# A loop on TensorE over the middle levels of a triangular inverse, and token products joined two by two

### What does this kernel compute?

```python
def step(S, inp):
    r_t, w_t, k_t, v_t, a_t, b_t = inp
    sa = jnp.einsum('bhij,bhj->bhi', S, a_t)
    S = S * w_t[:, :, None, :] + sa[..., None] * b_t[:, :, None, :] + v_t[..., None] * k_t[:, :, None, :]
    return S, jnp.einsum('bhij,bhj->bhi', S, r_t)

S_T, ys = lax.scan(step, s0.astype(jnp.float32),
                   (tm(rh), tm(decay), tm(kh), tm(vh), tm(-kk), tm(kk * ah)))
```

### Which lines change?

`levels_loop` runs levels 0 to 3 of the inverse as one loop of four passes on TensorE, with its waits computed from the loop's register; `head_slot` 0 sets its first instruction at the first slot of a fetch block. The products that were placed between the groups move out of it: k, with b, ahead of the loop; akt and rkt behind it; rbt to where xt is made. `two_grams` makes two of them at once: xt with rbt (same left operand, b) and akt with rkt (k), since a and r lie side by side, so that one matmul has 128 columns where two had 64. Even heads of both go to one pair of banks, odd heads to another, and VectorE masks each in halves. The banks of v, ta, b and k change: all four are now in pair 1. The first level's p0 groups follow v, with ta between them.

```diff
-    for u in range(UNITS):
-        if u == 0:
-            put(1, "abt", 0)
-            put(0, "x", 0)
-            put(3, "xt", 0)
+    def next_grams(u):
+        put(1, "abt", u)
+        put(1, "x", u)
+        put(0, "xt", u)
+        put(3, "rbt", u)
...
         put(1, "v", u)
+        put(2, "p0", u, 0, 0)
         put(1, "ta", u)
-        put(2, "p0", u, 0, 0)
-        put(3, "b", u)
         put(2, "p0", u, 0, 1)
+        put(1, "b", u)
+        put(1, "k", u)
...
+        put(0, "akt", u)
+        put(3, "rkt", u)
...
+            def two_grams(even, odd, lhs, u):
+
+                bufs = [into(even, u), into(odd, u)]
+                for h0 in range(0, NH, 2):
+                    for h, q in feature_to_row(h0):
+                        t0, f, o = u * P + 64 * q, feat_of(h), (h // 2) * 128
+                        out = bufs[h % 2][row_of(h, q), o:o + 128].rearrange("p (x t) -> p x t", x=2)
+                        last = mm(out, lhs[f, h // 2, t0:t0 + 64], t_ar[f, :, h // 2, t0:t0 + 64],
+                                  start=True, stop=True)
+                        if (h, q) == (NH - 1, 1):
+                            out_of((odd, u), last)
+                out_of((even, u), last)
...
+            def levels_loop(u):
+
+                def emptied_by(i, key, back=0):
+                    b, n = PAIR_FILL[key]
+                    pe.wait_ge(pair_emptied[b], i * 4 + 2 * (n - back))
+
+                pe.wait_ge(xt_ready, u + 1)
+                with nc.Fori(0, len(LEVELS_P) - 1, engines=[mybir.EngineType.PE],
+                             head_slot={mybir.EngineType.PE: 0}) as i:
+                    for g in range(2):
+                        emptied_by(i, ("p0", u, 0, g))
+                        emptied_by(i, ("p2", u, 0, g), 2)
+                        emptied_by(i, ("p1", u, 0, g), 1)
+                        pe.sem_inc(level_begun)
+                        inverse_rows(wide(pair("p1", u, 0, g)), g)
+                        emptied_by(i, ("p2", u, 0, g), 1)
+                        pe.sem_inc(level_begun)
+                        inverse_columns(wide(pair("p2", u, 0, g)), g, pair_filled[1])
+                        emptied_by(i, ("p1", u, 0, g))
+                        emptied_by(i, ("p0", u, 1, g), 1)
+                        pe.wait_ge(al_ready, i * 2 + (5 * u + 1) * 2 + g + 1)
+                        pe.sem_inc(level_begun)
+                        off_diagonal(wide(pair("p0", u, 1, g)), g)
...
             gram_rows("abt", t_b, t_a, 0, True)
             gram_rows("x", t_a, t_b, 0, True)
-            gram_rows("xt", t_b, t_a, 0)
+            two_grams("xt", "rbt", t_b, 0)
             for u in range(UNITS):
                 turned_rows("v", t_v, u)
-                turned_rows("ta", t_a, u)
-                off_diagonal(u, 0, 0)
+                pe.wait_ge(x_ready, u + 1)
+                for g in range(2):
+                    pe.wait_ge(al_ready, 5 * u * 2 + g + 1)
+                    off_diagonal(into("p0", u, 0, g), g)
+                    if g == 0:
+                        turned_rows("ta", t_a, u)
                 turned_rows("b", t_b, u)
-                off_diagonal(u, 0, 1)
-                for x in range(len(LEVELS_P) - 1):
-                    for g in range(2):
-                        inverse_rows(u, x, g)
-                        inverse_columns(u, x, g)
-                        off_diagonal(u, x + 1, g)
-                        if g == 0:
-                            if x == 0:
-                                turned_rows("k", t_k, u)
-                            elif x == 1:
-                                gram_rows("akt", t_k, t_a, u)
-                            elif x == 2:
-                                gram_rows("rbt", t_b, t_r, u)
-                            else:
-                                gram_rows("rkt", t_k, t_r, u)
+                turned_rows("k", t_k, u)
+                levels_loop(u)
+                two_grams("akt", "rkt", t_k, u)
+                for g in range(2):
+                    emptied_pair(pe, "p0", u, 4, g)
+                    emptied_pair(pe, "p2", u, 3, g)
+                    inverse_columns(into("p2", u, 4, g), g, pair_filled[1 + g])
...
+            def first_columns(u):
+                masked_of_two(XT, M_UP, 0, "xt", "rbt", u)
+                first_of_two(dve, "xt", "rbt", u)
+                dve.tensor_tensor(heads64(XT), heads64(XT), eye64, ALU.add).then_inc(xt_ready, 1)
+                masked_of_two(RBT, M_INCL, 1, "xt", "rbt", u)
...
-                    if x == 1:
-                        masked_halves(AKT, M_STRICT, "akt", u)
-                    elif x == 2:
-                        masked_halves(RBT, M_INCL, "rbt", u)
-                    elif x == 3:
-                        masked_halves(RKT, M_INCL, "rkt", u)
+                masked_of_two(AKT, M_STRICT, 0, "akt", "rkt", u)
                 add_group(XT, "p2", u, 4, 0)
                 add_group(XT, "p2", u, 4, 1)
+                masked_of_two(RKT, M_INCL, 1, "akt", "rkt", u)
```

More of the change, by code:

```diff
@@ L178, in put @@
         table[key] = (b, count[b])
+    def next_grams(u):
[3 more added lines that the diff above has]
+        put(3, "rbt", u)
+    next_grams(0)
     for u in range(UNITS):
-        if u == 0:
-            put(1, "abt", 0)
-            put(0, "x", 0)
-            put(3, "xt", 0)
         put(1, "v", u)
+        put(2, "p0", u, 0, 0)
         put(1, "ta", u)
-        put(2, "p0", u, 0, 0)
-        put(3, "b", u)
         put(2, "p0", u, 0, 1)
+        put(1, "b", u)
+        put(1, "k", u)
         for x in range(len(LEVELS_P) - 1):
@@ L194, in pair_fills @@
                 put(2, "p0", u, x + 1, g)
-                if g == 0:
-                    put(3, ("k", "akt", "rbt", "rkt")[x], u)
-        put(0, "w0", u)
+        put(0, "akt", u)
+        put(3, "rkt", u)
         put(1, "p2", u, 4, 0)
         put(2, "p2", u, 4, 1)
+        put(1, "w0", u)
         put(3, "state", u)
@@ L204, in pair_fills @@
         if u + 1 < UNITS:
-            put(1, "abt", u + 1)
-            put(1, "x", u + 1)
-            put(3, "xt", u + 1)
+            next_grams(u + 1)
     return table, tuple(count)
@@ L461, in emptied_pair, with first_of_two @@
             engine.wait_ge(pair_emptied[b], 2 * n)
+        level_begun = sem("level_begun")
+        def first_of_two(engine, *names):
+            *names, u = names
+            for name in names:
+                b, n = PAIR_FILL[name, u]
+                engine.wait_ge(pair_emptied[b], 2 * (n - 1) + 1)
         def two_banks(ap):
@@ L1054, in gram_rows, with off_diagonal @@
                 out_of((name, u), last)
[L1056 to L1059, removed]
-                else:
-                    pe.wait_ge(x_ready, u + 1)
-                buf = into("p0", u, x, g)
+            def two_grams(even, odd, lhs, u):
[9 more added lines that the diff above has]
+                out_of((even, u), last)
+            def off_diagonal(buf, g):
                 for h0 in range(8 * g, 8 * g + 8, 2):
@@ L1066, in off_diagonal, with inverse_rows @@
                         last = mm(buf[row_of(h, q), co], AL[r, co], X_[r, co], start=True, stop=True)
[L1067 to L1075, removed]
+                last.then_inc(pair_filled[2], 1)
+            def inverse_rows(buf, g):
                 for h0 in range(8 * g, 8 * g + 8, 2):
@@ L1079, in inverse_rows, with inverse_columns @@
                         last = mm(buf[half_of(q), co], XT[r, co], PP[r, co], start=True, stop=True)
[L1080 to L1086, removed]
+                last.then_inc(pair_filled[0], 1)
+            def inverse_columns(buf, g, filled_now):
                 for h0 in range(8 * g, 8 * g + 8, 2):
@@ L1090, in inverse_columns @@
                         last = mm(buf[r, co], PP[r, co], XT[r, co], start=True, stop=True)
-                out_of(("p2", u, x, g), last)
+                last.then_inc(filled_now, 1)
+            def levels_loop(u):
[19 more added lines that the diff above has]
+                        off_diagonal(wide(pair("p0", u, 1, g)), g)
             def both_chunks(name, u, parts, order, where):
@@ L1102, in _, with by_chunk @@
             gram_rows("x", t_a, t_b, 0, True)
-            gram_rows("xt", t_b, t_a, 0)
+            two_grams("xt", "rbt", t_b, 0)
             for u in range(UNITS):
                 turned_rows("v", t_v, u)
-                turned_rows("ta", t_a, u)
-                off_diagonal(u, 0, 0)
-                turned_rows("b", t_b, u)
-                off_diagonal(u, 0, 1)
-                for x in range(len(LEVELS_P) - 1):
-                    for g in range(2):
-                        inverse_rows(u, x, g)
-                        inverse_columns(u, x, g)
-                        off_diagonal(u, x + 1, g)
-                        if g == 0:
-                            if x == 0:
-                                turned_rows("k", t_k, u)
-                            elif x == 1:
```

(38 more changed lines are left out.)

### What did one profiled run look like?

How to read it: one execution, slowest core, us unless ns; L and a number is a source line. 1 busy time by engine, 2 the same in 40 slices (tenths; PEclk the granted TensorE clock), 3 DMA queues, 4 the chain that set the end, 5 groups by cost and what they waited for, 6 DMA issues and landing times.

```text
span 2856.0 us, 61038 instructions
## 1 busy us (share of the span) xinstructions
PE 2606.3 (91%) x25633; PEld 2356.9 (83%) x25633; DVE 1743.4 (61%) x3012; ACT 1139.2 (40%) x2194; POOL 355.8 (12%) x372
## 2 busy tenths in 40 slices
PE   6999969997777899999998988999998889899997
PEld 6999966776677646899997878999985568899997
DVE  6787966166444352777785126878745443678786
ACT  5454522133222101545451055444527762545453
POOL 3000000001221111100002120000008850100000
PEclk9999989999999657999998999999999997999999
DMA  5222320111000000222236522332322010132232
GB/s 197 94 88 91 109 79 16 59 62 44 4 5 5 35 30 30 89 91 86 89 125 151 137 78 72 108 101 89 103 71 68 22 46 30 63 101 81 93 112 72
DMA packets 46098, 215.85 MB, mean 76 GB/s; under 512 B 6256, under 2 KB 6384, under 8 KB 30096
## 3 DMA queue, kind: packets, MB, share of 16 engines
q1 hardware_dynamic: 37152, 174.34, 18.0%
q0 software_dynamic: 8720, 38.28, 4.6%
HBM read 202.49 MB, written 12.17 MB: 75 GB/s over the span
## 4 chain that ended last, share of the span: by engine, by line
PE 79%; DVE 6%; issue 5%; POOL 4%; ACT 4%; DMA 1%; POOLq 0%; SPq 0%; DVEq 0%; ACTq 0%
PE banks L729 28%; PE banks L690 20%; PE banks L864 7%; PE banks L943 4%; POOL arena L2970 1%; PE banks L1090 1%; PE banks L1273 1%; DVE ring_l L2149 1%; PE banks L1098 1%; PE banks L1052 1%; PE banks L1066 1%; DMA raw<-in_w_in 1%; PE banks L1300 1%; PE banks L895 1%; DVE rr L2206 1%
## 5 line engine op out<-in xcount | busy, mean ns | idle before, releaser
L729 PE MATMUL banks<-xop_h,ring_h 128*128 128x272 f32 x2296 | 662.8, 289 | 18.5 <-ACT banks L1739 7.3
L729 PE MATMUL banks<-xop_l,ring_h 128*128 128x272 f32 x2296 | 661.0, 288 | 0.0
L729 PE MATMUL banks<-xop_h,ring_l 128*128 128x272 f32 x2296 | 659.8, 287 | 0.0
L729 PEld LDWEIGHTS banks<-xop_h,ring_h 128*128 128x128 f32 x2296 | 433.3, 189 | 22.2 <-issue 5.9
L729 PEld LDWEIGHTS banks<-xop_h,ring_l 128*128 128x128 f32 x2296 | 433.1, 189 | 0.0
L729 PEld LDWEIGHTS banks<-xop_l,ring_h 128*128 128x128 f32 x2296 | 432.3, 188 | 0.0
L690 PE MATMUL banks<-hh,wh 128*128 128x272 f32 x1408 | 292.1, 289 | 1.1 <-DVE arena L2330 1.1
L690 PE MATMUL banks<-hl,wh 128*128 128x272 f32 x1408 | 291.1, 288 | 0.0
L690 PE MATMUL banks<-hh,wl 128*128 128x272 f32 x1408 | 289.0, 286 | 0.0
L1580 ACT ACTIVATE ring_h<-arena 128x512 fp32r<-128x512 f32 x328 | 205.9, 628 | 157.7 <-PE banks L729 56.5
L2149 DVE TENSOR_TENSOR ring_l<-arena,ring_h 128x512 fp32r<-128x512 f32 x328 | 224.9, 686 | 4.3 <-ACT ring_h L1580 3.0
(11 more groups left out here) (369 smaller groups left out, 4379.8 us busy)
## 6 DMA issues: line engine op xcount, KB each, us to landing
raw<-in_w_in SPq DMA_DIRECT2D x88, 1024.0 KB, 4.9
raw<-in_w_out SPq DMA_DIRECT2D x96, 384.0 KB, 3.1
raw<-in_w_out SPq DMA_DIRECT2D x32, 256.0 KB, 2.6
raw<-in_w_rk SPq DMA_DIRECT2D x8, 1024.0 KB, 5.0
arena<-in_pages_c POOLq DMA_DIRECT2D x32, 256.0 KB, 7.0
raw<-in_w_kv SPq DMA_DIRECT2D x6, 1024.0 KB, 5.0
raw<-in_w_v SPq DMA_DIRECT2D x4, 1024.0 KB, 4.8
raw<-in_w_o SPq DMA_DIRECT2D x4, 1024.0 KB, 4.9
```

The costliest lines, as they stand in the source:

```text
L729: ins = mm(pst[:, bank, 0:HALF], wt[:, w], x, start=first, stop=last, skip_group_check=True)
```

### How fast was the old version?

| | |
|---|---|
| time, median of 3 | 2869.67 us (2868.24 to 2871.89) |
| profiled execution | 2857.65 us, span 2856.0 us |
| TensorE matmul busy | 2606.3 us, 91% |
| TensorE weight load busy | 2356.9 us, 83% |
| VectorE busy | 1743.4 us, 61% |
| ScalarE busy | 1139.2 us, 40% |
| mean granted TensorE clock | 0.947 |

### Faster or slower?

Run time stayed within half a per cent, down by 0.37%.

The changed kernel took 2858.27 us (median of 13 runs, 2855.28 to 2863.71), the kernel before 2869.60 us beside it (13 runs, 2860.37 to 2871.89). The ratio is 0.9963, with a 95% interval of 0.9954 to 0.9971: 0.37% faster, where 0.93% was forecast.

What follows compares the result with a forecast made beforehand. TensorE's supply of instructions was taken to bound the WKV section. Stalls gone (7 to 8 us) plus 1.5, less 1.5 and about 1, net about 6.5 us a block, 26 in all: 2843 us, range 2824 to 2868.

Steps and rivals of the forecast that it cites:

- TensorE is held up by the supply of instructions: WKV section: TensorE stalls 1.0 to 1.4 us after every 126 matmul records, about 12 us a block, awaiting instructions, not data.
- A body that starts on a block boundary stays loaded: Levels loop: if the 192-record body, run four times, stays loaded, three passes need no new code.
- 7 to 8 of the 12 us of stalls a unit go: WKV section, each token block: the loop removes 7 to 8 us of about 12 us of TensorE issue stalls.
- The supply can run ahead during the loop: Levels loop: while three passes need no new code, instructions for what follows can be supplied ahead; no separate size given.
- The joined products are worth 1.5 us a unit, the chain of copies costs as much: Each block: 128 fewer records gain about 1.5 us; v, ta, b and k sharing one bank pair add 1.5 us of waits.
- Waits on registers and the branch cost about 1 us a unit: Levels loop: register arithmetic for waits, the branch and lost filler between levels take about 1 us a block.
- The other side: each backward branch fetches the body again: Levels loop: refetching adds 1.4 to 1.9 us per pass, register waits cost as much; about 2880 us; slower given 0.11.

### Why the direction was right and the size wrong

The forecast was 26 us faster, 2843 us; the kernel became 11.3 us faster, 2858.3 us, inside the range given.

**The main cause.** The loop's gain was real, and a large part of it was given back at the loop's entry. To stand at slot 0 the loop's head needs empty slots between the end of k and the next block of instructions. Ahead of unit 1's loop that block held 17 matmul records of work, where about 126 fill one, and TensorE waited for the block behind it: 3.72, 3.53 and 3.28 us of idle time in units 1 to 3, where unit 0, with some 24 slots left empty by the traces' counts, has 0.43 us. After the idle stretch the granted clock was 0.50 to 0.51, the lower of its two levels, and the first pass took 6.7 to 6.9 us instead of 5.06. Together that is about 5 us a unit, 14 us in three units (idle time 3.72 + 3.53 + 3.28 less 3 times 0.43 is 9.2 us; the first passes are 1.9, 1.7 and 1.6 us long of 5.06, another 5.2 us). With the heads of units 1 and 2 at other slots, and nothing else altered, these two idle times were 0.42 and 0.30 us, and the kernel took 2843.7 us beside 2863.3 for the kernel before; with b in another bank pair as well, 9.8 us less than the changed kernel on the same chip. The entry is not the whole miss: with the heads moved the ratio was 0.9936, some 18 us of the 26, with a first pass of 6.6 us left in unit 3 and waits for other engines of 21.2 us in the section, which had been 10.1 before the change.

Step by step:

- *TensorE is held up by the supply of instructions.* Right. Before, it stood still after every 126 or 127 matmul records in the levels of unit 1, for 0.6 to 1.4 us (the forecast read 1.0 to 1.4 from two of these stalls). With the four passes written out in the new order such stalls came back and the gain went: ratio 0.9995, against 0.9963 with the loop. The Trainium skill, page "Runtime: NRT & Kernel Launch", section "Instruction fetch mechanics", says that instructions come in blocks of 256 and that the next is fetched while the current one runs; 126 matmul records and as many weight loads, 252 instructions between two stalls, agree with that. It also says that the crossing is mostly hidden; here a stall of 0.6 to 1.4 us stood at it, and the measurement decides.
- *A body that starts on a block boundary stays loaded.* The passes after the first had no such stall, at 5.06 us each in unit 1. That the boundary is needed did not show: with no slot named, the later passes of unit 1 took 5.1 us too, and those of unit 0, where the body lay on three blocks by the count of records, 4.92, 4.82 and 4.49 us.
- *7 to 8 of the 12 us of stalls a unit go.* This step failed: 4.9 us a unit went, as TensorE's idle time for no named reason fell from 47.8 to 28.3 us in the WKV section of the trace. 10.5 us of the 28.3 stand ahead of the loops of units 1 to 3; without them 7.5 us a unit would have gone, with the joined products' share in it. The entry had no price in the sum: the empty slots were not counted as instructions to be supplied, nor the clock behind the idle stretch. The stretch ahead of the loop grew from 7.7 to 15.3 us in unit 1; the levels shrank from 29.8 to 21.7, with 256 records of k, akt, rbt and rkt moved out of them.
- *The supply can run ahead during the loop.* It did so for about a block only, by an estimate from the stalls. Three passes that needed no new code lasted 15 us, yet behind the loop of unit 1 a stall stood after 306 records (64 of the joined product, 64 of the column product and 178 behind them), at 798.62 us. The tail grew from 23.2 to 25.1 us, the joined akt and rkt among it.
- *The joined products are worth 1.5 us a unit, the chain of copies costs as much.* Neither shows in the sum, but both show in the waits. With the passes written out, the new order and the joined products took 12.4 us of unexplained idle time out of the section (3.1 us a unit) and put 10.6 us of waits for other engines in (2.7 us a unit); the section stayed at 246.6 us. In the changed kernel the waits for copies ahead of the turned products alone rose from 4.8 to 9.1 us, 1.1 us a unit. With b taken out of that chain the ratio was 0.9975, no better than the changed kernel's 0.9963, and with the heads moved as well the stretch ahead of the loop took 12.3 and 9.9 us, against 12.0 and 10.5 with the heads moved alone. Where a copy went, as in unit 1 of that run, the supply was waited for instead (1.91 us).
- *Waits on registers and the branch cost about 1 us a unit.* Mis-sized: three gaps of 0.22 to 0.23 us in a pass of 5.06 are 0.7 us a pass, 2.7 us in four. In unit 0 the same instructions took 4.8 us a pass, so what share the waits, the branch and the missing filler each have is not shown.
- *The other side: each backward branch fetches the body again.* It did not: no pass behind the first had a stall of 1 us or more, on two blocks or on three. (The 1.9 us that the forecast gave as its upper price is in none of the rows it named, which show 1.35 and 1.03.)

What stays open: in the traces the section became 3.8 us shorter (246.6 to 242.8), while the medians are 11.3 us apart. The profiled execution of before was 12 us faster than its median, and no other trace of it is there to say where the others spend that time. Why the block behind an almost empty one takes 4.2 to 4.3 us to come is not shown either.

### What carries over to other kernels?

Where small matmuls are unrolled and stall at a steady count of instructions, time is bought by fewer instructions to supply, and a loop does that; but slots left empty to place its head are supplied like instructions, so look at the idle time ahead of the first pass, unit by unit, and choose the slot where the code ahead ends, or name none. A unit of the same trace that escapes the cost, as unit 0 does here, is a first control; but unit 0 also came behind 9.1 us of idle time, and only the runs with moved heads part the two. An idle stretch that is taken away returns more than its length when the clock had fallen behind it.

### What did the runs show of the hardware that was not expected?

- A block of mostly empty slots took TensorE 4.30 us to get past, with 0.50 us of work in it, and one with 65 records of work 4.34 us; the stalls of unrolled code, with 126 or 127 records in a block, returned every 3.3 to 4.1 us in unit 1 before the change.
- A loop of 192 matmul records and as many weight loads ran its later passes without a stall of 1 us, whether its head stood at a block's first slot or not, and in one unit (passes of 4.92, 4.82 and 4.49 us) with its body on three blocks by the count of records.
- After a stretch of 5 us in which TensorE was busy for 1.28 us, the granted clock was 0.51 (1.2 GHz) for about 5 us, though every 5 us of this place had been at 1.00 before the change.
